# Memory splits behind each low-rank pair, a latent norm scale through PSUM, a key/value product in one bank per pair, and a first input pair stored without its scale

### What does this kernel compute?

```python
def first_block(x, ...):
    hn = rmsnorm(h, e_norm[j])
    u = hn @ e_w_in[j]                       # "ein": xb (causal conv, RG-LRU), q, f
    ...

def even_layer(x, mem, ...):                 # second model, latent attention (MLA)
    h = rms_norm(x, ev_norm_g) @ ev_w_in     # "evc": 512 columns cq, 256 columns ckv; "evkpe": 64
    cq  = rms_norm(cq, ev_q_norm_g)
    ckv = rms_norm(ckv, ev_kv_norm_g)
    q  = cq @ ev_w_uq                        # "uq", 512 -> 8 heads x 192
    kv = ckv @ ev_w_ukv                      # "ukv", 256 -> 8 heads x (128 key + 128 value)
    mk = rms_norm(mem, ev_mem_norm_g) @ ev_w_mem_kv   # "evmem"
    ...                                      # causal attention, MoBA, memory attention, gates
```

### What does the change do?

Four parts. (1) In the evc stage DVE now splits two memory pairs behind each of the three low-rank pairs (before: none behind the first, two behind the second, two behind the third, and two more after that each with a wait), and ACT's gains for memory pairs 2 and 3 sit two and one units later. (2) The latent norm gains of cq and ckv are applied by ACT into a PSUM bank and DVE splits from there in two operations (before: three DVE operations from and to SBUF). (3) `ukv` becomes a narrow stage, with one bank per pair and one DVE operation to store. (4) The first pair of `ein` is added up and stored ahead of the norm's root, without the scale, and is scaled in place after pair 1; one convolution block moves from pair 4 to pair 2 and one from pair 4 to pair 3.

```diff
-        self.narrow = self.name[:3] == "ple"
+        self.narrow = self.name in ("ple0", "ple1", "ukv")
...
-        GAIN = {"x": 0, "mem2": 8, "mem3": 16}
+        GAIN = {"x": 0, "mem2": 8, "cq": 16, "ckv": 18, "mem3": 19}
...
-                if (p, q) in ((1, 4), (1, 7), (2, 2), (2, 5)):
-                    memory_stream(2 * p - 2 + int(q in (5, 7)))
+                if (p, q) in ((1, 4), (1, 7), (2, 4), (2, 6)):
+                    memory_stream(2 * p - 2 + int(q in (6, 7)))
+
+            def rank_gain(name, j, bank, after):
+
+                act.wait_ge(x_ready, after)
+                act.wait_ge(pair_out, STORED["evc"] + j + 1)
+                for b in range(2):
+                    gain = col("ev_q_norm", 1, 2 * j + b) if name == "cq" else col("ev_kv_norm", 1, b)
+                    ins = af(spare(bank)[:, b, :], w[:, 29 + 2 * j + b, :], ACT.Copy, scale=gain)
+                    if b == 0:
+                        step.post(ins)
+                ins.then_inc(gained, 1)
 
             def rank_norms(p, par, q):
+                if p == 0 and q in (1, 3):
+                    rank_gain("cq", q // 2, 5 - q // 2, XR["mem2"] + 7 + q // 2)
+                if p == 0 and q == 5:
+                    rank_gain("ckv", 2, 5, XR["cq"] + 1)
                 if p == 1 and q in (4, 6):
                     j = q // 6
-                    act.wait_ge(pair_out, STORED["evc"] + j + 1)
+                    act.wait_ge(x_ready, XR["ckv"] + 1)
                     square("cq", j, w[:, 29 + 2 * j:31 + 2 * j, :])
                 if p == 2 and q == 4:
-                    act.wait_ge(pair_out, STORED["evc"] + 3)
                     square("ckv", 0, w[:, 33:35, :])
...
+            a, b = halves_of(ST["ein"], 0, 0)
+            step(ts(tb[:, :, :], b, 1.0, None, MUL))
+            tt(w[:, 32:34, :], a, tb[:, :, :], ADD).then_inc(pair_out, 1)
             root("x", RS_LAYER, D)
...
             for p in range(12):
                 at = 32 + 2 * p if p < 4 else 2 * p - 8
-                take(ST["ein"], p, p % 2, w[:, at:at + 2, :], RS_LAYER)
-                dve.wait_ge(pair_out, STORED["ein"] + p + 1)
+                if p:
+                    take(ST["ein"], p, p % 2, w[:, at:at + 2, :], RS_LAYER)
+                    dve.wait_ge(pair_out, STORED["ein"] + p + 1)
+                if p == 1:
+                    dve.wait_ge(pair_out, STORED["ein"] + 1)
+                    step(tt(w[:, 32:34, :], w[:, 32:34, :], along(rs[:, RS_LAYER, :], 2), MUL))
                 if p == 1:
                     bounds_in()
                 if p == 2:
-                    for n in range(3):
+                    for n in range(4):
                         convolve_block(n)
                 if p == 3:
                     bounds_out()
                     turned_scale(1)
-                    convolve_block(3)
+                    convolve_block(4)
                 if p == 4:
-                    for n in range(4, 8):
+                    for n in range(5, 8):
                         convolve_block(n)
...
             for p in range(3):
                 store("evc", w, 29, RS_LAYER, p, p + 1)
-                if p:
-                    for j in (2 * p - 2, 2 * p - 1):
-                        split_gained("mem2", j, j % 2, xb)
-            for j in range(4, 8):
+                for j in range(2 * p, 2 * p + 2):
+                    split_gained("mem2", j, j % 2, xb)
+            for j in range(6, 8):
                 split_gained("mem2", j, j % 2, xb)
             store("evkpe", w, 28, RS_LAYER)
             for j in range(2):
-                split(w[:, 29 + 2 * j:31 + 2 * j, :], col("ev_q_norm", 2, 2 * j), xs, 2 * j, XR["cq"] + j + 1)
-            split(w[:, 33:35, :], col("ev_kv_norm", 2, 0), xs, 4, XR["ckv"] + 1)
+                split_gained("cq", j, j, xs)
+            split_gained("ckv", 0, 0, xs[:, 4:6, :])
...
             for p in range(8):
-                store("ukv", w, 20 if p < 4 else 4, RS_KV, p, p + 1)
+                ukv, at = ST["ukv"], 2 * p + (20 if p < 4 else 4)
+                dve.wait_ge(unit_used, ukv.unit0 + (p + 1) * ukv.upp)
+                tt(w[:, at:at + 2, :], one_bank(ukv, p), along(rs[:, RS_KV, :], 2), MUL).then_inc(pair_out, 1)
+                dve.wait_ge(pair_out, ukv.pair0 + p + 1)
                 if p in (1, 2, 3):
                     rotate(p - 1, (p - 1) % 2, 0, *MLA_ROPE[p - 1])
```

More of the change, by code:

```diff
@@ L332, in banks, with one_bank @@
             return slice(at, at + (nb or st.nb))
-        def ple_bank(st, p):
+        def one_bank(st, p):
             bank = 2 * ((st.pair0 + p // 2) % 2) + p % 2
@@ L511, in product @@
                         if st.narrow:
-                            to = ple_bank(st, p)[:, b, :]
+                            to = one_bank(st, p)[:, b, :]
                             mm(to, w_hi[:, slot, at], x[:, x0 + k, 0:T], start=(k == 0), stop=False)
@@ L1182, in keep_ple @@
                 act.wait_ge(x_ready, XR["y1"] + p + 1)
-                af(pl_of(1, p), ple_bank(st, p), ACT.Copy).then_inc(pair_out, 1)
+                af(pl_of(1, p), one_bank(st, p), ACT.Copy).then_inc(pair_out, 1)
             def tail(l, norm, gain):
@@ L1872, in keep_ple @@
                 dst = w[:, 2 * p + 16:2 * p + 18, :] if p < 4 else ob[:, 2 * p + 24:2 * p + 26, :]
-                cp(dst, ple_bank(st, p)).then_inc(pair_out, 1)
+                cp(dst, one_bank(st, p)).then_inc(pair_out, 1)
             step(nc.vector.memset(am[:, 0:1024], 0.0))
```

### What does the profiler show before the change?

One profiled execution on the slowest core, in us unless ns is written; L12 is line 12 of the kernel. 1 busy time (PEld: TensorE's weight loads), 2 busy tenths in 40 slices (PEclk: granted clock), 3 DMA queues, 4 the chain that ended last, 5 costly groups with the idle time before them and its releaser, 6 DMA issues.

```text
span 2293.3 us, 38564 instructions
## 1 busy us (share of the span) xinstructions
PE 2187.2 (95%) x12244; PEld 1879.9 (82%) x12244; DVE 1226.9 (53%) x1893; ACT 1250.1 (55%) x2249; POOL 1781.3 (78%) x1401
## 2 busy tenths in 40 slices
PE   8999998999999999989998899999999999989997
PEld 6887887888888887878887778888888888867886
DVE  5556765345661267733565754535644664378612
ACT  5475456565545465555664355446655544466654
POOL 6788686988989866789887757776699878645696
PEclk9999999999999999999999999999999999999998
DMA  7565434666667544456665435564476655533464
GB/s 244 179 183 169 124 108 148 187 185 186 186 189 212 178 132 129 125 172 190 184 199 159 147 98 159 174 182 139 136 212 187 198 181 180 176 105 116 133 189 133
DMA packets 211827, 379.05 MB, mean 165 GB/s; under 512 B 23648, under 2 KB 34528, under 8 KB 211552
## 3 DMA queue, kind: packets, MB, share of 16 engines
q1 hardware_dynamic: 207360, 369.52, 53.1%
q10 hardware_dynamic: 4320, 7.66, 1.0%
HBM read 374.99 MB, written 2.10 MB: 164 GB/s over the span
## 4 chain that ended last, share of the span: by engine, by line
PE 39%; POOL 35%; issue 21%; DVE 4%; POOLq 1%; ACT 1%; DVEq 0%; ACTq 0%
POOL w_lo L438 34%; PE ps L517 23%; PE ps L518 12%; PE ps L636 1%; PE ps L785 1%; POOLq L437 1%; DVE ps L1521 0%; DVE tb L1520 0%; DVE w L1526 0%; ACT w_hi L894 0%; PE ps L591 0%; PE ps L547 0%; PE ps L504 0%; PE ps L807 0%; PE ps L505 0%
## 5 line engine op out<-in xcount | busy, mean ns | idle before, releaser
L438 POOL TENSOR_TENSOR w_lo<-raw,w_hi 128x512 fp32r<-128x512 f32 (+1 forms) x1386 | 1766.3, 1295 | 491.3 <-ACT w_hi L894 444.7
L894 ACT ACTIVATE w_hi<-raw 128x512 fp32r<-128x512 f32 (+1 forms) x1420 | 859.2, 619 | 750.2 <-PE ps L518 672.6
L517 PE MATMUL ps<-xa,w_hi 128*128 128x512 f32 x2832 | 1018.8, 403 | 31.2 <-POOL w_lo L438 18.4
L518 PE MATMUL ps<-xa,w_lo 128*128 128x256 f32 x2832 | 796.8, 281 | 0.0
L517 PE MATMUL ps<-xb,w_hi 128*128 128x512 f32 x2160 | 769.0, 401 | 5.8 <-DVE ob L1873 3.0
L517 PEld LDWEIGHTS ps<-xa,w_hi 128*128 128x128 f32 x2832 | 538.2, 190 | 165.2 <-issue 18.9
L518 PE MATMUL ps<-xb,w_lo 128*128 128x256 f32 x2160 | 605.6, 280 | 0.0
L518 PEld LDWEIGHTS ps<-xa,w_lo 128*128 128x128 f32 x2832 | 540.6, 191 | 1.0
L517 PEld LDWEIGHTS ps<-xb,w_hi 128*128 128x128 f32 x2160 | 406.9, 188 | 107.5 <-issue 3.2
L518 PEld LDWEIGHTS ps<-xb,w_lo 128*128 128x128 f32 x2160 | 408.7, 189 | 0.6
L1520 DVE TENSOR_SCALAR tb<-ps 128x512 f32<-128x512 f32 (+1 forms) x120 | 82.4, 687 | 345.7 <-PE ps L518 344.5
(11 more groups left out here) (330 smaller groups left out, 2143.4 us busy)
## 6 DMA issues: line engine op xcount, KB each, us to landing
raw<-w_gate_dram SPq DMA_DIRECT2D x128, 256.0 KB, 3.0
raw<-w_ogz_dram SPq DMA_DIRECT2D x128, 256.0 KB, 3.0
raw<-w_odin_dram SPq DMA_DIRECT2D x128, 256.0 KB, 3.0
raw<-w_evmoba_dram SPq DMA_DIRECT2D x112, 256.0 KB, 3.0
raw<-w_ein_dram SPq DMA_DIRECT2D x96, 256.0 KB, 3.2
raw<-w_evout_dram SPq DMA_DIRECT2D x80, 256.0 KB, 2.9
raw<-w_odgate_dram SPq DMA_DIRECT2D x72, 256.0 KB, 3.0
raw<-w_einz_dram SPq DMA_DIRECT2D x64, 256.0 KB, 3.0
```

The source lines that it names most:

```text
L438: nc.gpsimd.tensor_tensor(w_lo[:, slot, 0:n], raw[:, at, 0:n], w_hi[:, slot, 0:n].bitcast(F32), SUB).then_inc(lo_pool, 1)
L517: mm(ps[:, bank + b, :], w_hi[:, slot, at], x[:, x0 + k, :], start=(k == 0), stop=False)
L518: ins = mm(ps[:, bank + b, 0:T], w_lo[:, slot, at], x[:, x0 + k, 0:T], start=False, stop=(k == st.blocks - 1))
L894: af(w_hi[:, slot, 0:n], raw[:, at, 0:n], ACT.Copy).then_inc(act_rounded, 1)
```

### How long did it take before?

| what | value |
|---|---|
| median of 3 runs | 2289.75 us (2288.11 to 2289.97) |
| the profiled execution | 2295.09 us, span 2293.3 us |
| PE busy | 2187.2 us (95%), 12244 matmuls |
| POOL busy | 1781.3 us (78%) |
| ACT busy | 1250.1 us (55%) |
| DVE busy | 1226.9 us (53%) |
| chain that ended last | PE 39%, POOL 35%, issue 21%, DVE 4% |
| projection of pair 1 of `evc` to the end of `ukv` | about 1190 to 1324 us |
| `ukv` stage and its three rotations | about 1297 to 1324 us |

### What was predicted before the run?

The prediction took PE as nearly always busy, with gains at three places where it waits. Its terms, 2.2 + 6.3 + 2 + 7 = 17.5 us, less 1.5 us coming back, made 2273.7 us, between 2267 and 2281.

### What happened to the run time?

New time over old: 0.9875, so faster.

The changed kernel took 2260.77 us (median of 4, 2254.70 to 2268.87), the kernel before 2288.93 us in the same comparison. The ratio is 0.9875, with a 95% interval of 0.9849 to 0.9901. Times 2288.93 that is 28.6 us faster (23 to 35); the two medians are 28.2 us apart. The ratio is an estimate of its own, so the two medians are up to 2 us further apart or closer together than it says. The profiled execution of the changed kernel took 2268.87 us, the longest of its four, so the traces show a little less than the medians.

The account below looks back on a forecast made before the run.

Parts of the forecast that it names:

- a value of nothing for the fourth: Latent cq and ckv splits: made cheaper, but they come while PE works through evmem, so worth nothing.
- 2.2 us for the start: Program start: PE's 2.21 us wait for DVE's first stored pair goes, as the unscaled store fits ahead of the root.
- 6.3 + 2 for evc and evkpe: evc and evkpe: 6.3 us fewer waits for weights, plus 2 us from faster clock on the matmuls behind the long wait.
- 7 for the key/value product: ukv: two of three DVE operations per pair go, about 11.6 us with gaps, of which 7 us counted as gain.
- 1.5 us that would come back: Whole program: 1.5 us of the gain returns as later waits on POOL, which is nearly as loaded as PE.
- 2 us for the gain of memory pair 6: evkpe: 2 us of waiting stays, since this gain still needs a split made after pair 2's store.
- the discount: ukv: only 7 of 11.6 us counted, as the stage then hangs on PE's matmuls, the rotations' exchange and turning the values.

### Why was the prediction right in its places and wrong in its size?

**The cause.** The kernel became 28.6 us faster (ratio 0.9875, 0.9849 to 0.9901) because three stretches in which TensorE waited for VectorE were shortened; in one of them it waited by way of ScalarE, which stood before a memory gain until VectorE had split an earlier pair, and so did not round TensorE's weights. Each was changed alone in the kernel before: the order of the memory splits gave 9.8 us (6.4 to 13.3), the key/value product 9.6 us (6.0 to 13.0), the start with the convolution's move 5.7 us (3.0 to 8.5). They add to 25.1 us, within the interval of the whole (23 to 35). The fourth part, the latent norm scale through PSUM, gave nothing that shows: without it the ratio was again 0.9875, and the stretch in which the latents are split took 50.3 us against 50.1 in the changed kernel.

**What the prediction said.** It named these three places and a value of nothing for the fourth, and summed 2.2 us for the start, 6.3 + 2 for evc and evkpe and 7 for the key/value product, less 1.5 us that would come back, for 2273.7 us in a range from 2267 to 2281. The median was 2260.77 us, outside the range. The places and the direction were right. Three terms were mis-sized: the start, the key/value product, and the 1.5 us to come back. The terms for evc and evkpe were near.

How far a stretch's gain can be read from two traces is limited. Each of the runs behind these numbers left a trace, eight in all, and for each stretch three or four of them have the old code and three or four the new. The means below are over these.

**The start, 2.2 us forecast.** The wait of 2.21 us for the first pair's store went, as forecast. The step that failed was to take it as the only cost: TensorE also waited 3.99 us at about 82 us for the last convolution block, and 2.11 us after, since VectorE got there earlier with fewer blocks left. Slow clock behind the first wait makes the rest: from 30 to 50 us it was 0.93 and 0.90 before and 1.00 after. The stretch gained 5.8 us between the traces of before and after, and 6.7 us as a mean (67.2 us in three traces with the old start, 60.5 in four with the new); alone it gave 5.7 us (3.0 to 8.5). With the early store but the convolution left in place, TensorE waited 4.21 us and the gain was 3.7 us (-0.5 to 7.6), so what the moved blocks are worth in time is not settled. The clock's part varies: another run with the old start had the wait of 2.2 us and a clock of 1.00 behind it, and behind the shorter convolution wait it was 0.83 from 80 to 90 us in the trace of after, as before, and 1.00 in the three other kernels with that start. The diff takes convolution block 3 from pair 3 to pair 2 and block 4 from pair 4 to pair 3 (the summary of the change has the first of these wrong), and the prediction did not ask who waits for them.

**evc and evkpe, 6.3 us of waits and 2 us of clock forecast.** The waits were right to half a microsecond: 2.54 + 5.73 us became 2.34 us, 5.9 us less, where I had left 2 us for the gain of memory pair 6. ScalarE's gain of that pair did wait there, 2.58 us, for VectorE's split behind the last low-rank pair. The clock looks under-sized in the two traces: the same 96 matmuls were busy 21.68 us before and 17.54 us after, 4.1 us of clock, because the shorter wait had been followed by slow clock too (0.80 from 1210 to 1217 us), which the prediction did not read. The stretch gained 10.2 us there. But two of the four traces with the old order took 1.3 and 1.5 us less than this one, and two of the four with the new order 1.3 and 1.4 us more; the means are 29.5 and 20.6 us, a gain of 8.9 us beside the 8.3 forecast. So 4.1 us is the high end, and this term came out nearly right.

**Key/value product, 7 us of 11.6 forecast.** VectorE was the chain, as said: with two operations per pair put back into the changed kernel, 9 us of the gain went (ratio 0.9914 against 0.9875), TensorE waited 6.13 us ahead of the first scores, and the stage up to the first mask took 44.6 us, against 44.7 before and 35.2 after. The mis-sized term is the discount. I took TensorE's own work, rotations and turned values to eat 4.6 of 11.6 us by feel. In the trace TensorE's waits fell from 11.0 to 2.7 us, and the stage by 9.5 us. The first 16 score matmuls behind the waits took 6.79 us before and 5.61 after, and 4.22 us in two other kernels with the new product, so part of the gain comes behind the stage: up to the first gate pair it was 10.3 us in these two traces and 13.0 as a mean (62.7 us in four traces with the old product, 49.7 in three with the new). Two of the waits, 2.98 and 1.76 us, in which a pair's product stood until the pair two before it was stored, were in the trace of before and not in the sum.

**1.5 us to come back as waits on GpSimd.** None came back: over the whole program TensorE's waits at L517 for `w_lo` were 21.0 us before and 15.1 us after. The lead shrank by 3.7 us in the last part of the profiled execution, where the code is the same. Unchanged stretches drift like that between executions: with the key/value product alone the lead over the kernel before was already 6.7 us at pair 2 of `evc`, ahead of its changed code. One pair of traces places the gain; the timed runs, and means over several traces, size it.

**The latent gains, nothing forecast.** That held. VectorE's three splits ran from 1233.24 to 1247.36 us, 14.1 us, and take 4.3 us of VectorE's time after; TensorE worked through the memory product meanwhile in both, with no wait longer than 0.4 us.

### What carries over to other kernels?

When TensorE is the bound and another engine makes it wait, add up all its waits in the stretch, not the one that the changed line ends, and read the granted clock behind each: here 4 to 8 us less waiting in a stretch came with 1 to 4 us less in slow matmuls in the two traces. The clock's part differs from one execution to the next, so read it in several. Ask of every operation that a diff only moves who waits for it; with the early store in place, two convolution blocks one pair earlier took a wait from 4.21 to 1.90 us. And time taken off an engine that is the chain of a short stage came back nearly whole (9.5 of 11.6 us), while a saving of 10 us on the same engine beneath a long product was worth nothing.

### What did the runs show of the hardware?

VectorE's operations from and to SBUF were slow beside GpSimd's, and slowed it. Those of the latent splits before took 1.32 to 1.67 us each; one of the same 128x512 shape with a PSUM bank as its source took 0.69 us (timeline of DVE before, then after):

```profile
1236.03 1.67 DVE L1498 TENSOR_TENSOR xs<-tb,xs 128x512 fp32r<-128x512 f32 x1
1237.73 1.66 DVE L1494 TENSOR_TENSOR tb<-w,cols 128x512 f32<-128x512 f32 x1
```

```profile
1215.29 0.69 DVE L1583 TENSOR_TENSOR xs<-ps,xs 128x512 fp32r<-128x512 f32 x1
```

GpSimd's units meanwhile took 17.07 / 11 = 1.55 us each before and 8.81 / 7 = 1.26 us each after (timeline of POOL, before and after):

```profile
1231.44 17.07 POOL L438 TENSOR_TENSOR w_lo<-raw,w_hi 128x512 fp32r<-128x512 f32 x11
```

```profile
1213.26 8.81 POOL L438 TENSOR_TENSOR w_lo<-raw,w_hi 128x512 fp32r<-128x512 f32 x7
```

The Trainium skill ("SBUF — State Buffer", SBUF: two separate sides) has VectorE operations with two SBUF inputs and GpSimd operations that read SBUF lock each other out of a shared pair of ports for a whole instruction; these durations agree. The start shows it more sharply, where VectorE works on 128x8 tiles in SBUF (timeline of DVE before, then after):

```profile
39.76 0.17 DVE L1643 TENSOR_TENSOR small<-cols 128x8 f32<-128x8 f32 x1
```

```profile
38.21 1.15 DVE L1660 TENSOR_TENSOR small<-cols 128x8 f32<-128x8 f32 x1
```

It is the same instruction. Before, GpSimd was idle from 37.78 to 40.50 us. After, one of its units ran from 37.72 to 39.33 us, and VectorE's instruction ended about 0.02 us later; VectorE's next two took 1.22 us each and ended about 0.02 us after GpSimd's next two units. So the time spent behind GpSimd is inside the duration that the profile shows. The in-place scaling that the early store brings in ran beside GpSimd's units too, and took 1.77 us for 128x512.

In evmem the change took load off two engines, and the time still did not move by it, since neither was waited for: TensorE's longest wait on GpSimd there was 0.37 us after. By these runs, putting a PSUM bank in place of an SBUF tile pays only where one of the two engines is waited for.

The second thing is the size of the clock's share. Behind PE's waits of 2.41, 0.95 and 6.13 us ahead of the first scores, the same 16 matmuls took 6.79, 5.61 and 7.54 us. With the key/value product alone they took 4.22 us behind a wait of 0.94 us, and in three kernels with the old product 5.57, 6.24 and 6.38 us behind one of 2.40 us, so the wait just ahead does not settle the clock by itself; what else does was not tried.
